# The inverse root of two norms: from ACT's logarithm and exponential to a power on POOL

**Profile.** The page is one execution under the profiler, slowest core; times in us unless marked ns, Lnnn a source line. Parts: engine busy times, 40 slices in busy tenths (PEclk is TensorE's granted clock), DMA queues, the critical chain, the costliest instruction groups (busy, mean ns, idle before and its releaser), DMA issues.

```text
span 627.7 us, 11281 instructions; the slowest of 8 cores (615.5 to 627.7 us)
## 1 busy us (share of the span) xinstructions
PE 536.5 (85%) x4486; PEld 490.0 (78%) x4486; DVE 393.4 (63%) x941; ACT 189.6 (30%) x403; POOL 159.3 (25%) x206
## 2 busy tenths in 40 slices
PE   0559999998998987149999997989878999999993
PEld 0247979998997987149877785868878999999993
DVE  2356752868359689981688876771337656565653
ACT  3544533544234332103254343233432000000003
POOL 0100004200362637888101899700000000000000
PEclk9979989999898998657899999595998999999998
DMA  8977520133526988502666665467263777778601
GB/s 243 326 216 225 166 67 1 34 113 105 98 65 164 251 283 246 210 0 71 178 220 213 232 226 198 187 213 283 67 219 111 254 249 250 247 250 257 196 0 39
DMA packets 55112, 109.44 MB, mean 174 GB/s; under 512 B 19340, under 2 KB 31188, under 8 KB 54548
## 3 DMA queue, kind: packets, MB, share of 16 engines
q1 hardware_dynamic: 52468, 104.00, 52.8%
q10 hardware_dynamic: 2592, 4.72, 2.0%
HBM read 101.65 MB, written 7.05 MB: 173 GB/s over the span
## 4 chain that ended last, share of the span: by engine, by line
PE 57%; DVE 19%; POOL 7%; DMA 6%; SPq 5%; ACT 4%; issue 3%; DVEq 0%; ACTq 0%
PE ps L2082 15%; PE ps L1692 8%; PE ps L2073 7%; PE ps L1916 6%; PE ps L1694 4%; DMA araw<-wts 3%; POOL lanes_late L752 3%; DVE ptmp L1372 3%; POOL ptmp L749 3%; DVE lanes L1375 3%; SPq L505 3%; PE ps L1832 3%; PE ps L2013 3%; DVE acc L1232 2%; DVE XN L1305 2%
## 5 line engine op out<-in xcount | busy, mean ns | idle before, releaser
L1692 PE MATMUL ps<-hH,wH 128*128 128x384 f32 x192 | 68.3, 356 | 0.0
L1694 PE MATMUL ps<-hL,wH 128*128 128x384 f32 x192 | 66.4, 346 | 0.0
L1584 DVE SCALAR_TENSOR_TENSOR fa<-ps,cst,fa 128x120 f32<-128x120 f32 (+1 forms) x176 | 60.7, 345 | 6.2
L749 POOL TENSOR_TENSOR ptmp<-XT,lanes_late 128x31 f32<-128x31 f32 (+15 forms) x62 | 35.7, 575 | 46.5 <-DVE lanes_late L1365 41.8
L1116 ACT ACTIVATE fa<-fa 128x144 f32<-128x144 f32 x22 | 7.1, 323 | 126.3 <-DVE fa L1584 126.3
L1692 PE MATMUL ps<-hH,wL 128*128 128x384 f32 x192 | 45.2, 344 | 0.0
L1832 PE MATMUL ps<-uW,raw 128*128 128x212 f32 (+1 forms) x192 | 42.7, 387 | 2.3 <-ACT cbW L983 1.5
L1832 PEld LDWEIGHTS ps<-uW,raw 128*128 128x128 f32 x192 | 39.6, 231 | 3.2 <-issue 2.8
L1232 DVE SCALAR_TENSOR_TENSOR acc<-ps,wqk,acc 128x378 f32<-128x378 f32 (+1 forms) x64 | 28.4, 505 | 19.4 <-ACT acc L866 19.1
L752 POOL TENSOR_TENSOR lanes_late<-lanes_late,ptmp 128x31 f32<-128x31 f32 (+15 forms) x62 | 38.4, 619 | 4.9
L1692 PEld LDWEIGHTS ps<-hH,wH 128*128 128x128 f32 x192 | 37.1, 193 | 1.6 <-issue 1.5
(11 more groups left out here) (308 smaller groups left out, 1264.0 us busy)
## 6 DMA issues: line engine op xcount, KB each, us to landing
raw<-wts SPq DMA_DIRECT2D x61, 512.0 KB, 5.8
wF<-wts SPq DMA_DIRECT2D x50, 512.0 KB, 5.6
wX<-wts SPq DMA_DIRECT2D x24, 512.0 KB, 4.7
kv<-tok_d SPq DMA_DIRECT2D x18, 512.0 KB, 4.9
araw<-wts SPq DMA_DIRECT2D x16, 512.0 KB, 9.9
X<-xT SPq DMA_DIRECT2D x4, 1152.0 KB, 12.7
tok_d<-stage ACTq DMA_DIRECT2D x18, 256.0 KB, 3.6
gbA<-grow_d SPq DMA_DIRECT2D x18, 128.0 KB, 5.4
```

What stands on the lines that cost most here:

```text
L749: gp.tensor_tensor(tmp, XT[g][:, j:j + 1, k:Q].broadcast_to([P, k, n]), lanes_late[:, 0:k, j:j + 1].broadcast_to([P, k, n]), ALU.mult).the ...
L1584: last = V.scalar_tensor_tensor(out, lat[:, dx:dx + COLS, rows_in], w(dy, dx), out, ALU.mult, ALU.add)
L1692: last = M(bank3(side, n), lhs, hH[k][:, c], start=(k == 0 and not lo), stop=bool(lo and k == KT - 1))
L1694: M(bank3(side, n), lhs, hL[k][:, c], start=False, stop=False)
```

**Starting point.**

- median of 3 runs: 628.75 us (628.29 to 630.82)
- profiled execution: 629.55 us; span of its slowest core (core 1) 627.7 us
- spans of the 8 cores: 615.5 to 627.7 us
- granted clock: 0.920 to 0.943 by core
- busy, share of the span: PE 85%, DVE 63%, ACT 30%, POOL 25%
- DVE's wait for rstd at the second norm: 2.5 us, once
- DVE's wait for rstd at the last norm: 3.7 us, once

**Computes.**

```python
def rmsnorm(x, w):
    xf = x.astype(jnp.float32)
    y = xf * lax.rsqrt(jnp.mean(xf * xf, axis=-1, keepdims=True) + EPS)
    return (y * w.astype(jnp.float32)).astype(x.dtype)

    # in block():
    x = x + gate1 * y                                        # y: the mixer's output
    h = rmsnorm(x, norm2_w) * (1 + scale2) + shift2          # the second norm
    x = x + gate2 * conv_glu(h, row_len, w_up, ffn_conv_w, w_down)

y_prompt = rmsnorm(xp, final_norm_w)                         # the last norm
y_sample = rmsnorm(xs, final_norm_w)
```

**Change tried.** At both norms ACT only scales the sum out of PSUM and adds epsilon (Identity). POOL, which has nothing else to do then, raises the result in place to the power -0.5, with the exponent read from a constant column that DVE writes at the start. ACT's logarithm and exponential at these two norms are gone, as is the small logarithm ahead of the second norm. The other two uses of logarithm and exponential (first norm, norm of o) stay.

```diff
@@ POOL, at the end of its program
+            def inverse_root(means, norm):
+
+                pool.wait_ge(s["mean_ready"], norm)
+                gp.tensor_tensor(means, means, biases[:, 4:5].broadcast_to([P, means.shape[1]]), ALU.pow).then_inc(s["rstd_ready"], 1)
+
+            inverse_root(rstd2[:], 1)
+            inverse_root(rstd3[:], 2)
@@ ACT
-            A(qSq[0:1, 0, 0:1], biases[0:1, 0:1], ACT.Ln)
             act.wait_ge(s["st_done"], NT + 1)
-            A(rstd2[:], ps[:, 2, 0:W10], ACT.Ln, scale=1.0 / D, bias=biases[:, 0:1]).then_inc(s["act_step"], 1)
-            act.wait_ge(s["act_step"], 4)
-            A(rstd2[:], rstd2[:], ACT.Exp, scale=-0.5).then_inc(s["rstd_ready"], 1)
-
+            A(rstd2[:], ps[:, 2, 0:W10], ACT.Identity, scale=1.0 / D, bias=biases[:, 0:1]).then_inc(s["mean_ready"], 1)
...
             act.wait_ge(s["st_done"], NT + 2)
-            A(rstd3[:], ps[:, 3, 0:W8], ACT.Ln, scale=1.0 / D, bias=biases[:, 0:1]).then_inc(s["act_step"], 1)
-            act.wait_ge(s["act_step"], 5)
-            A(rstd3[:], rstd3[:], ACT.Exp, scale=-0.5).then_inc(s["rstd_ready"], 1)
+            A(rstd3[:], ps[:, 3, 0:W8], ACT.Identity, scale=1.0 / D, bias=biases[:, 0:1]).then_inc(s["mean_ready"], 1)
@@ DVE, at the start
+            V.memset(biases[:, 4:5], -0.5)
```

More of the change, by code:

```diff
@@ L301, in build @@
     low_d = nc.dram_tensor("low_d", (CH, TT_, 2 * H * CH), F32, kind="Internal").ap()
-    names = ("sq_tok cst_in mat_in ones_in x_in0 x_in1 x_in2 x_in3 xw_in bias_set oz act_step sc_ready ada_used ada_second "
+    names = ("sq_tok cst_in mat_in ones_in x_in0 x_in1 x_in2 x_in3 xw_in bias_set oz act_step sc_ready mean_ready ada_used ada_second "
              "modrow_ready modps_ready mod_ready sq_ready sq_used sq_last st_done rstd_ready u_ready hH_ready hL_ready "
```

**Estimate beforehand.** Both norms were taken as bound by an unhidden chain of TensorE, ACT and DVE. Removing logarithm, exponential and table loads frees 3.7 us, POOL's powers cost 2.2, so 1.5 us won: 627.2 us, range 625.0 to 631.5.

**Outcome.** The kernel now needs 7.6% more time.

The kernel became slower: 676.54 us (674.35 to 678.98, 4 runs) against 628.52 us for the kernel before (626.71 to 630.82, 4 runs), 48.0 us more. The ratio is 1.0763, 95% interval 1.0712 to 1.0814. The profiled execution took 676.78 us, its slowest core (core 2) 675.0 us. In most executions of the experiments further down some pairs of cores ran at a lower granted clock than the others, whatever the kernel, so kernels are compared there over the spans of pairs of cores that both kept 0.90 or more, and the rows shown are from cores on which the channel mixer between the two norms took its usual 145 us.

The account below looks back on a forecast made before the run.

Parts of the forecast that it names:

- What bounds the kernel there: Both norms: a chain TensorE, ACT, DVE with no other work to hide it; second-norm gain or loss passes to the end.
- What the change removes: Exponentials and table loads at both norms, less handoffs: 1.55 us left at the second norm, 2.15 us at the last.
- the term for POOL's power: POOL at both norms: two to three times a subtraction's time, 1.2 us for 178 columns and 1.0 us for 144.
- The rival: POOL's power takes ten times a subtraction, 5.2 and 4.3 us: 5.8 us lost, 634.6 us; slower by over 0.5%: 0.17.

**Why the prediction was wrong.**

The main cause of the measured outcome is the price of one operation: POOL takes 28.73 us to raise 178 columns to a power and 23.30 us for 144, and at both norms all other engines wait for it. A straight line through the two gives (28.73 - 23.30) / 34 = 0.160 us per column and 0.3 us per instruction; it foretells 14.5 us for 89 columns, and 14.54 us were measured when only these were raised. With the operation alone changed to a multiplication the same two instructions took 0.48 and 0.43 us, so it is neither the form of the instruction nor the engine's long idleness. What POOL does in its 160 ns per column no run shows.

- **What bounds the kernel there: right.** The prediction said that both norms lie on a chain with nothing to hide them, and that a gain or a loss at the second norm would pass through to the end. With the power the stages became 27.15 and 21.04 us longer, the channel mixer between them stayed at 145 us, and the kernel lost 48.0 us. With the power at the second norm alone, the stage there took 30.33 us and the one at the last norm its old 7.01 us: each norm pays for itself.
- **What the change removes: right.** The prediction gave POOL's work 3.7 us to fit into, the time that the exponentials and table loads had held the chain. With a multiplication in the power's place the two stages became 2.93 us shorter with 0.48 + 0.43 = 0.91 us of work on POOL in them, so 3.84 us had been there.
- **The step that failed: the term for POOL's power.** It was put at 1.2 and 1.0 us, two to three times a subtraction of the same size, because no row had a power and the subtraction (523 ns for 175 columns) was the only foothold. It measured 28.73 and 23.30 us, more than 20 times that term and 55 times the subtraction. The row of one arithmetic operation said nothing of how far above it another lies.
- **The rival was named and sized far too small.** A power that costs ten times a subtraction was the prediction's strongest way to the other side, but it came to 634.6 us, 42 us short. With the two measured durations, 52.0 us together, in its sum, that gives 628.75 + 52.0 - 3.7 = 677.1 us, against 676.54. So the rest of the sum holds, and one factor was a guess.
- **The range and the chances leaned on that guess.** At most 3.7 us could be won and the loss had no bound, yet the range ended at 631.5 us and a loss of over 0.5% had a chance of 0.17. The change breaks even at 3.7 us / 322 columns = 11 ns per column, what an instruction costs at the least counted in, and 160 were measured. A term without a row belongs into the range with its whole uncertainty, not with the middle of a guess.

The Trainium skill, ScalarE: Activation LUTs, section "Table sets: the hidden batching unit", says that cheap functions such as identity are in every table set. By that, no table load stands ahead of the new activations, and the trace agrees: 16 table loads before, 12 after, the four at these norms gone. The same page of the Trainium skill, section "What ACT_TABLE_LOAD costs", adds to the load of 1283 ns a drain of about 1380 ns. The trace of the kernel before differs: at the second norm the first activation ends at 468.34 us and the exponential starts at 469.65, 1.31 us later with the load in between, and at the last norm an activation starts at 619.90, 0.01 us after a load's end (618.61 + 1.28 = 619.89). So about 1.3 us is the whole price here.

**What to carry to other kernels.**

An idle engine is free only for work whose price on it has been seen: before an operation is moved onto a chain where all wait, time that very operation once, at two sizes, and read price per instruction and per column from them. Here that would have shown 160 ns per column, where the table loads and exponentials had held the chain for about 4 us in all. What remains worth having is the 2.9 us by which the two stages became shorter when a cheap operation stood in the power's place. That kernel computes no norm, and in the time of a whole kernel the gain was not resolved. Whether another way to an inverse root, or a power on fewer columns with tokens laid over partitions, gets it was not tried.

**What the runs showed of the hardware.**

- The power of two operands on POOL costs 160 ns per column and 0.3 us per instruction, whatever the partitions (64 or 128) and for an exponent of 1.0 as for -0.5. The line is drawn through 144 and 178 columns (23.30 and 28.73 us) and gives 14.5 us for 89, where 14.54 were measured, and 28.6 us for 177, where 28.58 were. It is a little low for a single column, 0.46 us against 0.57.
- A multiplication of the same form took 0.48 us for 178 columns and 0.43 for 144, some 60 times and 55 times less.
- A pause of TensorE of 32.1 us cost hardly more afterwards than the one of 5.0 us had: the 16 matmuls behind it took 4.50 us instead of 4.36, the first 6 us of the mixer ran at a granted clock of 0.70 instead of 0.73, and the rest at 1.00 in both.
